# The overflow entry of a mixture-of-experts layer moved ahead of the last scatter, rows turned by transpositions, and clears moved behind a norm

### What does this kernel compute?

```python
for l in range(DEPTH):                                   # DEPTH = 2
    h = rms_norm(x, norm1_g[l]) * (1.0 + scale1) + shift1
    p = h @ w_in[l]
    ...                                                  # rwkv7 / retention / pool mixers, with states from zero
    x = x + gate1 * mixed
    h = rms_norm(x, norm2_g[l]) * (1.0 + scale2) + shift2
    # top 8 of 64 experts for each token; for each expert e and its tokens:
    #   y[token] += weight * (silu(h @ we_gate[e]) * (h @ we_up[e])) @ we_down[e]
    y = moe_ffn(h, ...)                                  # routed + shared
    x = x + gate2 * y
return rms_norm(x, final_g)
```

### What does the change do?

TensorE gives its go for the first block's weights before the last four pairs. VectorE makes the first block's one-hots and the clears of `oy` and `oGwT` in the last pair, ahead of its lower parts. The first gather stands in front of the last scatter and the first turn behind it, in other banks (4 and 5, and 6) and outside the branch. `block_turn` uses `turn`, a transposition, in place of a matmul with the identity. At the start of a layer `normalise()` comes before the three clears.

```diff
@@ -695,18 +695,13 @@
                     for h in range(2):
                         step(NEXP // 4 - 2 + b, h, b, b == 1)
 
+                act.wait_ge(S["o_rows_full"], 1)
+                copy(orow[0:64, 0:512], bank[4][0:64, :], "o_rows_copied")
                 act.wait_ge(S["list_ready"], 1)
                 more = act.value_load(oint[0:1, 32:33], min_val=0, max_val=31)
+                act.wait_ge(S["o_rows_full"], 2)
+                copy(oxg, bank[6][:, :].rearrange("p (k s) -> p k s", k=DC), "o_xg_copied")
                 with act.If(more > 0):
-
-                    def next_block(n):
-
-                        act.wait_ge(S["o_rows_full"], n * 2 - 1)
-                        copy(orow[0:64, 0:512], bank[6][0:64, :], "o_rows_copied")
-                        act.wait_ge(S["o_rows_full"], n * 2)
-                        copy(oxg, bank[4][:, :].rearrange("p (k s) -> p k s", k=DC), "o_xg_copied")
-
-                    next_block(1)
                     with act.Fori(0, more) as t:
                         act.wait_ge(S["o_gu_y_full"], t * 2 + 3)
                         copy(gu[:, 0:256], bank[5][:, 0:256], "o_silu_ready")
@@ -818,11 +813,11 @@
             for l in range(L):
                 chain[0] = 0
 
+                b0 = PROWS["bada"][0]
+                normalise()
                 v.memset(pT[:, :, 0:1], 0.0)
                 v.memset(Sbd[:, :, :], 0.0)
                 link(v.memset(Rbd[:, :, :], 0.0))
-                b0 = PROWS["bada"][0]
-                normalise()
 
                 def mod_item(m):
 
@@ -1116,7 +1111,17 @@
                 tell(v.tensor_scalar(oblk[:, :], oint[:, :], 3, None, ALU.bitwise_and), "list_ready")
                 dve.wait_ge(S["list_ready"], 1)
 
-                def step(quad, h, b, onehots_too):
+                def block_onehots(t):
+
+                    e = dve.value_load(oexp[0:1, bass.ds(t, 1)], min_val=0, max_val=NEXP - 1)
+                    b = dve.value_load(oblk[0:1, bass.ds(t, 1)], min_val=0, max_val=3)
+                    numbers = K("iota")[:, bass.ds(b * 64, 64)]
+                    for n in range(NT):
+                        last = v.tensor_scalar(G[:, 0, n, 0, :], numbers, posn[:, n, bass.ds(e, 1)], None,
+                                               ALU.is_equal)
+                    tell(last, "o_g_ready")
+
+                def step(quad, h, b, onehots_too, first_block_too=False):
                     pair = quad * 2 + h
                     dve.wait_ge(S["gt_full"], pair + 1)
                     v.tensor_reduce(wslot[0:64, 0:1], bank[7][0:64, 0:2], AX.X, ALU.add)
@@ -1126,6 +1131,10 @@
                          "hid_ready")
                     if h == 1 and onehots_too:
                         onehots(quad + 2, b)
+                    if first_block_too:
+                        v.memset(oy, 0.0)
+                        tell(v.memset(oGwT, 0.0), "o_scatter_ready")
+                        block_onehots(0)
                     for half in range(2):
                         cols = slice(512 * half, 512 * half + 512)
                         dve.wait_ge(S["y_hi"], pair * 2 + (half + 1))
@@ -1139,31 +1148,16 @@
                             step(it * 2 + b, h, b, True)
                 for b in range(2):
                     for h in range(2):
-                        step(NEXP // 4 - 2 + b, h, b, False)
-
-
+                        step(NEXP // 4 - 2 + b, h, b, False, b == 1 and h == 1)
+
+                def row_copied(full, b):
+
+                    dve.wait_ge(S["o_rows_full"], full)
+                    tell(v.tensor_copy(orow[0:64, 512:1024], bank[b][0:64, :]), "o_rows_copied")
+
+                row_copied(1, 5)
                 more = dve.value_load(oint[0:1, 32:33], min_val=0, max_val=31)
                 with dve.If(more > 0):
-                    v.memset(oy, 0.0)
-                    tell(v.memset(oGwT, 0.0), "o_scatter_ready")
-
-                    def block_onehots(t):
-
-                        e = dve.value_load(oexp[0:1, bass.ds(t, 1)], min_val=0, max_val=NEXP - 1)
-                        b = dve.value_load(oblk[0:1, bass.ds(t, 1)], min_val=0, max_val=3)
-                        numbers = K("iota")[:, bass.ds(b * 64, 64)]
-                        for n in range(NT):
-                            last = v.tensor_scalar(G[:, 0, n, 0, :], numbers, posn[:, n, bass.ds(e, 1)], None,
-                                                   ALU.is_equal)
-                        tell(last, "o_g_ready")
-
-                    def row_copied(full):
-
-                        dve.wait_ge(S["o_rows_full"], full)
-                        tell(v.tensor_copy(orow[0:64, 512:1024], bank[7][0:64, :]), "o_rows_copied")
-
-                    block_onehots(0)
-                    row_copied(1)
                     with dve.Fori(0, more) as t:
                         block_onehots(t + 1)
                         e = dve.value_load(oexp[0:1, bass.ds(t, 1)], min_val=0, max_val=NEXP - 1)
@@ -1175,7 +1169,7 @@
                                                        posn[:, n, bass.ds(e, 1)], wn[:, n, bass.ds(e, 1)],
                                                        ALU.is_equal, ALU.mult)
                         tell(last, "o_g_ready")
-                        row_copied(t * 2 + 3)
+                        row_copied(t * 2 + 3, 7)
                         dve.wait_ge(S["o_silu_ready"], t * 2 + 2)
                         tell(v.tensor_tensor(hid[:, :, 0:64], sg[:, :, 0:64],
                                              bank[5][:, 256:512].rearrange("p (f s) -> p f s", f=2)[:, :, 64:128],
@@ -1661,35 +1655,35 @@
                     for b in range(2):
                         for h in range(2):
                             step(it * 2 + b, h, b, False, False)
+                pe.sem_inc(S["o_gu_y_full"], 2)
                 for b in range(2):
                     for h in range(2):
                         step(NEXP // 4 - 2 + b, h, b, False, b == 1)
+
+                def block_gather(told, banks):
+
+                    pe.wait_ge(S["o_g_ready"], told)
+                    for half in range(2):
+                        for m in range(NT):
+                            for h, src in enumerate((htokH, htokL)):
+                                last = mm(bank[banks[half]][0:64, :], G[:, 0, m, 0, :],
+                                          src[:, m, 512 * half:512 * half + 512],
+                                          m == 0 and h == 0, m == NT - 1 and h == 1)
+                    last.then_inc(S["o_rows_full"], 1)
+
+                def block_turn(n, b):
+
+                    pe.wait_ge(S["o_rows_copied"], n * 2)
+                    pe.sem_inc(S["sync_steps"], 1)
+                    for k in range(DC):
+                        last = turn(bank[b][:, k * 64:k * 64 + 64], orow[0:64, k * P:k * P + P], 64)
+                    last.then_inc(S["o_rows_full"], 1)
+
+                block_gather(1, (4, 5))
+                more = pe.value_load(oint[0:1, 32:33], min_val=0, max_val=31)
                 scatter(PAIRS - 1, 1)
-
-
-                pe.wait_ge(S["list_ready"], 1)
-                more = pe.value_load(oint[0:1, 32:33], min_val=0, max_val=31)
-                pe.sem_inc(S["o_gu_y_full"], 2)
+                block_turn(1, 6)
                 with pe.If(more > 0):
-
-                    def block_gather(told):
-
-                        pe.wait_ge(S["o_g_ready"], told)
-                        for half in range(2):
-                            for m in range(NT):
-                                for h, src in enumerate((htokH, htokL)):
-                                    last = mm(bank[6 + half][0:64, :], G[:, 0, m, 0, :],
-                                              src[:, m, 512 * half:512 * half + 512],
-                                              m == 0 and h == 0, m == NT - 1 and h == 1)
-                        last.then_inc(S["o_rows_full"], 1)
-
-                    def block_turn(n):
-
-                        pe.wait_ge(S["o_rows_copied"], n * 2)
-                        for k in range(DC):
-                            last = mm(bank[4][:, k * 64:k * 64 + 64], orow[0:64, k * P:k * P + P],
-                                      K("ident", 0, 64)[:, 0:64])
-                        last.then_inc(S["o_rows_full"], 1)
 
                     def block_scatter():
 
@@ -1700,8 +1694,6 @@
                                           oGwT[rows, :], False, True, skip_group_check=True)
                         return last
 
-                    block_gather(1)
-                    block_turn(1)
                     with pe.Fori(0, more) as t:
                         pe.wait_ge(S["o_xg_copied"], t + 1)
                         pe.wait_ge(S["o_loaded"], t * 32 + 32)
@@ -1711,13 +1703,13 @@
                                           k == 0, k == DC - 1, skip_group_check=True)
                         last.then_inc(S["o_gu_y_full"], 1)
                         pe.wait_ge(S["o_scatter_ready"], t * 2 + 1)
```

(8 more changed lines are left out.)

### What did one profiled run look like?

The page is one execution under the profiler, slowest core; times in us unless marked ns, Lnnn a source line. Parts: engine busy times, 40 slices in busy tenths (PEclk is TensorE's granted clock), DMA queues, the critical chain, the costliest instruction groups (busy, mean ns, idle before and its releaser), DMA issues.

```text
span 1662.2 us, 28521 instructions
## 1 busy us (share of the span) xinstructions
PE 1606.9 (97%) x11760; PEld 1187.8 (71%) x11760; DVE 544.7 (33%) x1053; ACT 402.8 (24%) x763; POOL 16.9 (1%) x26
## 2 busy tenths in 40 slices
PE   3999999999999999999999999999999999999998
PEld 2887988666666667666568879886666666676665
DVE  6496655111111111111225866651111111111113
ACT  3032213222222222222121322132222222222222
POOL 0002000000000000000000020000000000000000
PEclk8999999999999999999999999999999999999998
DMA  9987013999999999995679961139999999999952
GB/s 382 376 295 271 6 46 110 380 417 418 417 417 418 419 417 418 416 408 222 235 259 331 319 235 45 52 112 381 417 418 417 417 418 418 418 417 416 405 221 102
DMA packets 128476, 528.01 MB, mean 318 GB/s; under 512 B 11351, under 2 KB 51229, under 8 KB 86813
## 3 DMA queue, kind: packets, MB, share of 16 engines
q1 hardware_dynamic: 124240, 525.41, 79.8%
q10 hardware_dynamic: 4172, 1.68, 0.4%
HBM read 526.00 MB, written 1.05 MB: 317 GB/s over the span
## 4 chain that ended last, share of the span: by engine, by line
PE 94%; DVE 2%; DMA 2%; ACT 1%; issue 0%; SPq 0%; PEld 0%; PEldq 0%; DVEq 0%
PE bank L1216 90%; PE bank L1219 4%; DMA scratch<-in_w_ada 1%; DMA ring<-in_we_up 1%; ACT scratch L495 1%; DVE hT L809 1%; DVE scratch L950 0%; DVE rstd L763 0%; DVE rstd L1199 0%; DVE scratch L989 0%; DVE hT L1206 0%; ACT hT L518 0%; DVE hT L788 0%; ACT scratch L612 0%; ACT rstd L498 0%
## 5 line engine op out<-in xcount | busy, mean ns | idle before, releaser
L1216 PE MATMUL bank<-scratch 128*64 128x256 f32 (+5 forms) x3864 | 488.6, 379 | 5.5 <-ACT scratch L495 4.8
L1216 PEld LDWEIGHTS bank<-scratch 128*64 128x64 f32 (+2 forms) x3864 | 310.2, 153 | 165.2 <-issue 79.6
L495 ACT COPY scratch<-bank 128x512 f32<-128x512 f32 (+3 forms) x341 | 184.7, 547 | 953.8 <-PE bank L1216 873.1
L1216 PE MATMUL bank<-ring,scratch 128*64 128x256 f32 (+1 forms) x2800 | 379.4, 426 | 5.0 <-DMA ring<-in_we_up 3.6
L1216 PEld LDWEIGHTS bank<-ring,scratch 128*64 128x64 f32 x2800 | 198.8, 138 | 165.7 <-issue 80.2
L1216 PE MATMUL bank<-hT,ring 128*128 128x256 f32 x1184 | 264.1, 384 | 5.6 <-ACT hT L518 5.6
L1216 PEld LDWEIGHTS bank<-hT,ring 128*128 128x128 f32 x1184 | 227.0, 193 | 37.8 <-issue 6.1
L1132 DVE SCALAR_TENSOR_TENSOR y_lower<-bank,scratch,y_upper 128x512 fp32r<-128x512 f32 x128 | 96.1, 751 | 329.4 <-ACT y_upper L685 329.4
L1122 DVE TENSOR_REDUCE scratch<-bank 64x1 f32<-64x2 f32 x64 | 9.7, 151 | 404.4 <-PE bank L1216 404.4
L1216 PE MATMUL bank<-onehots_turned,y_upper 128*128 128x256 f32 x512 | 130.2, 293 | 3.1 <-DVE y_lower L1132 3.1
L685 ACT ACTIVATE y_upper<-bank,scratch 128x512 fp32r<-128x512 f32 x128 | 87.9, 687 | 157.1 <-PE bank L1216 157.1
(11 more groups left out here) (207 smaller groups left out, 902.6 us busy)
## 6 DMA issues: line engine op xcount, KB each, us to landing
ring<-in_we_gate SPq DMA_DIRECT2D x70, 1024.0 KB, 9.9
ring<-in_we_up SPq DMA_DIRECT2D x70, 1024.0 KB, 14.0
ring<-in_we_down SPq DMA_DIRECT2D x70, 1024.0 KB, 11.7
scratch<-in_we_gate SPq DMA_DIRECT2D x64, 1024.0 KB, 10.2
scratch<-in_we_up SPq DMA_DIRECT2D x64, 1024.0 KB, 14.2
scratch<-in_we_down SPq DMA_DIRECT2D x64, 1024.0 KB, 12.6
ring<-in_w_ada SPq DMA_DIRECT2D x48, 1024.0 KB, 7.2
ring<-in_w_in SPq DMA_DIRECT2D x24, 1024.0 KB, 10.4
```

The costliest lines, as they stand in the source:

```text
L495: nc.scalar.copy(out_, in_).then_inc(S[told], 1)
L1216: return nc.tensor.matmul(out_, lhsT, rhs, start=start, stop=stop, **kw)
```

### How long did it take before?

| | |
|---|---|
| time, median of 3 runs (lowest to highest) | 1664.27 us (1663.80 to 1664.52) |
| profiled execution | 1663.97 us, span 1662.2 us |
| TensorE (PE) busy | 1606.9 us, 97% of the span |
| VectorE (DVE) / ScalarE (ACT) busy | 544.7 / 402.8 us |
| chain that ended last | PE 94%, DVE 2%, DMA 2%, ACT 1% |
| granted TensorE clock, mean | 0.986 |
| overflow, first layer | five rounds, gate and up of the first from 799.39 us, of the later ones about 11.9 us apart, next layer's norm from 864 us |
| overflow, second layer | one round, gate and up from 1629.08 us |
| last matmul of the last pair's down, first layer | 788.58 us |

### What was expected?

TensorE was taken as the bound, its matmuls back to back save at the overflow entry. Entries 6.6 + 5.6, turns 5.4 and seam 1.4 sum to 19.0 us less: 1645.3 us, range 1641.0 to 1651.0.

### Faster or slower?

Run time went down by 1.5%.

The kernel took 1640.18 us, the median of four executions (1635.12, 1635.38, 1644.97 and 1645.13), against 1664.03 us before (1661.36 to 1664.52). The ratio is 0.9854, 95% interval 0.9829 to 0.9879: 23.9 us less. The forecast was 1645.3 us with a range of 1641.0 to 1651.0. The time fell, as forecast, and the range's lower end was 0.8 us too high.

What follows compares the result with a forecast made beforehand.

Steps and rivals of the forecast that it cites:

- the overflow entry: Head of the overflow blocks in each layer: earlier weights and gather before scatter save 6.6 us in the first, 5.6 second.
- the long gate and up: First gate and up at the first layer's entry: 5.25 us from the clock falling after the wait, 3.45 at full clock.
- some 16 us earlier: Entry: weights are asked for this much earlier, when the pair before last has gone down, so they have landed.
- The turns: Six turns beside the entries, each 1.0 instead of 2.00 us: four gain 0.85 us, two gain 1.0, 5.4 us together.
- the loss to the weights: Four later turns: TensorE needs weights about 7.6 us after the last gate-up, they come at about 7.7; 0.85 us counted.
- The seam: Start of each layer: normalising 0.9 us earlier without two clears of 0.38 us and their waits; 1.4 us as a mean.
- The strongest way to the other side: Entries: register load and branch drain TensorE's queue, clock falls, six later turns keep their length; about 1668 us; slower 0.01.

### Why the forecast had the side and the size of the change, and missed its range

**The main cause.** Over half of the gain is the overflow entry: 13.2 of 23.9 us. From the start of the last down to the end of the first gate and up it took 19.71 and 18.59 us in the two layers before and 12.56 us in both after. The forecast gave 6.6 + 5.6 = 12.2 us. The steps, each from one profile: with the weights asked for earlier and nothing else the entries took 16.64 and 18.03 us, with everything but the transpositions 13.84 us each, with the transpositions too 12.56 us. So in the first layer the early weights took 3.07 us off, by the wait (2.19 us for the weights became 0.76 us for a copy) and by the full clock for the gate and up behind it (3.6 instead of 5.25 us). The gather in front of the scatter took off 2.80 us, most of it the two idle times of 1.57 us for the last lower part and 0.78 us for the copies, which other work now fills. The shorter turn took off 1.28 us. In the second layer the same steps gave 0.56, 4.19 and 1.28 us. The parts need one another: with the weights late and the rest of the change in, the entries were 18.25 and 19.55 us, and the kernel took 1653.1 us.

**The clock at the entry.** The forecast put the long gate and up down to the clock falling behind the wait for weights. That is not the whole of it: with the early weights alone this wait was gone in both layers, and in the second the gate and up still took 5.33 us, behind the idle times of 1.57, 0.78 and 0.76 us of the old order. The entry got its full clock in both layers only with the early weights and the new order together. The weights were asked for 14.4 us earlier as counted from the last down, where the forecast had some 16 us; they had landed either way.

**The turns.** The forecast took a turn from 2.00 to 1.0 us and named as its pace four whole 128-column transpositions in 0.66 us, by which eight take 1.3 us. It measured 0.71 us, so the gain was 1.29 us a turn. Of this the second layer's round got 1.30 us. The first layer's five rounds got 4.01 us together, since four of them now wait for their up weights, as the forecast said: they took 11.27, 11.17, 11.14 and 11.31 us against 11.9 us, so each handed back 0.53 to 0.70 us, of which the trace shows 0.31 to 0.47 us as a wait. Both layers' rounds together gave 5.3 us, as against 5.4 forecast. That it came so near is partly luck: the gain of a turn was sized too small (1.0 and not 1.29 us), and so was the loss to the weights (0.15 and not 0.53 to 0.70 us a round). With the rows turned by matmul again the rounds took 58.75 and 11.15 us, as before the change. The Trainium skill, "Perfetto Trace Analysis", section "Transposes", says: "Ensure logical transpose operations use transpose, as opposed to a standard matmul." This trace agrees, at 0.71 against 2.00 us for the same rows.

**The seam.** With the three clears behind the norm the start of the first layer took 0.73 us less and the seam between the layers 0.97 us less, 1.7 us against 1.4 us forecast for both. The forecast missed a second part: behind the 2.44 us wait of before, the first matmuls of the second layer's input projection ran at a granted clock of 0.83 over 10 us. So it was in all three profiles with the clears in front of the norm (waits of 2.44 and 2.45 us); in all five with the clears behind it (waits of 1.47 and 1.48 us) it was 1.00. The stretch behind it held two falls before and none after and was 3.06 us longer, so this one is worth about 1.5 us, as an estimate from that row.

**The step that failed.** The forecast put everything outside the entries, rounds and seam at nothing: it counted the clock at the entries alone, and its range had no term for executions of one program that differ. The touched stretches came to 20.2 us, and 21.7 us with the fall behind the seam; 19.0 us were forecast. 1664.3 less 21.7 is 1642.6 us, inside the range. What lies beyond is TensorE's clock in the mixers and the router ahead of the experts, where waits of 0.36 to 1.46 us stand between groups of small matmuls. It came and went from one execution of the same program to the next: the kernel after took 1635.1, 1635.4, 1636.4, 1638.3, 1644.6, 1644.9, 1645.0 and 1645.1 us, with mean granted clocks of 0.994, 0.994, 0.996, 0.991 and four times 0.989. In two profiles of it the stretch up to the first layer's last down was 741.15 us and 747.74 us, with no work changed. So it was chance on which side of the range's end the median fell: it lay between two executions at 1635 us and two at 1645 us, and four more executions of the same kernel had a median of 1641.45 us, inside the range. The Trainium skill, "TensorE: Matmul & The Clock Gate", "Part 1: The HAM clock gate", says of a kernel's start that the number of slow matmuls differs between runs of the same kernel. Here the same was seen in the middle of the kernel, with 5.43 and 3.11 us for one group of thirty matmuls.

**Open.** The kernel before showed mean clocks of 0.981 to 0.988 in its executions, and the kernel after 0.989 to 0.996. The falls that the change takes away at the entries and the seam make up part of this. Whether it also makes falls in the mixers and the router rarer, by moving them in time or by chance, was not settled. Counted in stretches of 10 us, the profiles of the kernel after had none and three such falls, the five kernels with a part of the change taken out or put in alone had one to five, and the kernel before had three, the one behind the seam left out. The two long stretches took together 1480.0 us in the profile with none, 1483.1 us with one, and 1494.5 us with five. Single profiles cannot say how often a kernel has how many. What starts a fall in one execution and not in the next stays open too.

**The strongest way to the other side**, at about 1668 us, was a register load and branch that drain TensorE's queue in the middle of the entry. It did not come: the scatter followed the gather without a recorded wait, and gate and up ran at 3.67 us in both layers.

### What carries over to other kernels?

A wait for weights at the head of a rare branch is removed by asking for them earlier, and what is reordered in front of it pays only then: the new order and the shorter turn gave 9.6 us at the two entries with early weights and 0.5 us with late ones. When a chain is shortened, look at what the next transfer needs; here four rounds of the first layer handed 0.5 to 0.7 us of 1.29 back. Before giving a range, look at the spread of the executions' granted clocks, and compare profiles by stretches that hold the change, not by their spans: the spans differed by 28.9 us and the touched stretches by 20.2.

### What did the runs show of the hardware that was not expected?

- A 64-row turn as eight transpositions took 0.71 us, 0.09 us each; whole 128-column ones took about 0.17 us each in a group of four (0.66 us). These are the lengths of the groups shared out.
- At the seam the granted clock fell behind a wait of 2.44 or 2.45 us in three of three profiles and held behind one of 1.47 or 1.48 us in five of five.
- In a row of small matmul groups it fell behind a wait of 0.57 us, and held behind the same wait in another execution. With three waits of 1.57, 0.78 and 0.76 us in a row it held in one layer (gate and up in 3.67 us) and fell in the other (5.33 us) of one execution.
- Executions of one program on one core differed by up to 12 us (1655.84 to 1667.83 us) with granted clocks of 0.990 and 0.981.
